# Exchanging rotary halves by ScalarE row copies instead of a TensorE permutation

**Profile.** One profiled execution on the slowest core, in us unless ns is written; L12 is line 12 of the kernel. 1 busy time (PEld: TensorE's weight loads), 2 busy tenths in 40 slices (PEclk: granted clock), 3 DMA queues, 4 the chain that ended last, 5 costly groups with the idle time before them and its releaser, 6 DMA issues.

```text
span 1774.1 us, 21987 instructions
## 1 busy us (share of the span) xinstructions
PE 1743.8 (98%) x8734; PEld 1460.2 (82%) x8734; DVE 1061.9 (60%) x1428; ACT 843.9 (48%) x1187; POOL 145.3 (8%) x140
## 2 busy tenths in 40 slices
PE   8999999999999999999999999999999999999997
PEld 6888888888898888888888888888888988888886
DVE  7887876654557534354597777666554664343545
ACT  7575655554445414131466755655544553232223
POOL 0111221111200000000001112111111000000000
PEclk9999999999999999999999999999999999999999
DMA  4221112122342222222321221122124222222222
GB/s 152 66 79 60 60 60 70 62 72 77 117 140 72 96 95 95 95 95 96 110 86 63 75 72 48 60 72 71 62 82 154 84 95 95 94 97 95 95 93 74
DMA packets 47638, 152.37 MB, mean 86 GB/s; under 512 B 5296, under 2 KB 9776, under 8 KB 47536
## 3 DMA queue, kind: packets, MB, share of 16 engines
q1 hardware_dynamic: 45520, 147.02, 25.2%
q10 hardware_dynamic: 2016, 3.94, 0.6%
HBM read 146.75 MB, written 4.19 MB: 85 GB/s over the span
## 4 chain that ended last, share of the span: by engine, by line
PE 90%; DVE 5%; ACT 3%; issue 1%; DMA 1%; SPq 0%; POOL 0%; ACTq 0%; DVEq 0%
PE bank L545 83%; PE bank L550 4%; PE bank L839 1%; PE bank L799 1%; DVE w_lo L1533 1%; DMA x<-in_x 1%; DVE hf L1580 0%; DVE x L1589 0%; ACT dn L1048 0%; ACT dn L1046 0%; PE bank L649 0%; ACT w_hi L991 0%; DVE of L1652 0%; PE bank L554 0%; ACT h_hi L1027 0%
## 5 line engine op out<-in xcount | busy, mean ns | idle before, releaser
L545 PE MATMUL bank<-h_hi,w_hi 128*128 128x512 f32 (+1 forms) x1224 | 478.1, 391 | 6.2 <-DVE h_lo L1568 4.1
L545 PE MATMUL bank<-h_hi,w_lo 128*128 128x512 f32 (+1 forms) x1224 | 473.2, 387 | 0.0
L545 PE MATMUL bank<-h_lo,w_hi 128*128 128x512 f32 (+1 forms) x1224 | 473.0, 386 | 0.0
L991 ACT ACTIVATE w_hi<-raw 128x1024 fp32r<-128x1024 f32 (+2 forms) x269 | 271.1, 1013 | 228.8 <-DMA raw<-in_w 228.4
L1533 DVE TENSOR_TENSOR w_lo<-raw,w_hi 128x1024 fp32r<-128x1024 f32 (+2 forms) x269 | 316.8, 1181 | 65.1 <-ACT w_hi L991 58.8
L545 PEld LDWEIGHTS bank<-h_hi,w_hi 128*128 128x128 f32 x1224 | 230.7, 189 | 56.5 <-issue 7.0
L545 PEld LDWEIGHTS bank<-h_hi,w_lo 128*128 128x128 f32 x1224 | 230.6, 188 | 46.9
L545 PEld LDWEIGHTS bank<-h_lo,w_hi 128*128 128x128 f32 x1224 | 230.7, 189 | 44.9 <-issue 1.4
L545 PE MATMUL bank<-u_hi,w_hi 128*128 128x512 f32 (+1 forms) x560 | 211.4, 377 | 0.0
L545 PE MATMUL bank<-u_hi,w_lo 128*128 128x512 f32 (+1 forms) x560 | 211.0, 377 | 0.0
L545 PE MATMUL bank<-u_lo,w_hi 128*128 128x512 f32 (+1 forms) x560 | 211.0, 377 | 0.0
(11 more groups left out here) (250 smaller groups left out, 2754.3 us busy)
## 6 DMA issues: line engine op xcount, KB each, us to landing
raw<-in_w SPq DMA_DIRECT2D x251, 512.0 KB, 3.3
x<-in_x SPq DMA_DIRECT2D x16, 256.0 KB, 3.7
side_raw<-in_w SPq DMA_DIRECT2D x6, 512.0 KB, 4.9
x_spill<-x ACTq DMA_DIRECT2D x8, 256.0 KB, 2.3
x<-x_spill SPq DMA_DIRECT2D x8, 256.0 KB, 3.3
out_y<-x SPq DMA_DIRECT2D x8, 256.0 KB, 2.2
raw<-in_w SPq DMA_DIRECT2D x8, 192.0 KB, 2.5
raw<-in_w SPq DMA_DIRECT2D x8, 128.0 KB, 2.4
```

The lines of the kernel that those rows point to most:

```text
L545: mm = pe.matmul(o, s, m, start=start and i == 0 and j == 0, stop=last and i == n - 1 and j == 2, skip_group_check=True)
L991: act.activation(chunk_in(gc, w_hi, side_hi)[:, 0:w], chunk_in(gc, raw, side_raw)[:, 0:w], ACT.Copy)\
```

**Starting point.**

| what | value |
| --- | --- |
| median of 3 runs | 1776.14 us (1775.68 to 1776.45) |
| profiled execution, its own time | 1775.92 us |
| its span in the profile | 1774.1 us |
| TensorE matmuls busy | 1743.8 us, 98%, 8734 instructions |
| VectorE busy | 1061.9 us, 60%, 1428 instructions |
| ScalarE busy | 843.9 us, 48%, 1187 instructions |
| GpSimd busy | 145.3 us, 8%, 140 instructions |
| chain that ended last | PE 90%, DVE 5%, ACT 3% |
| mean granted TensorE clock | 0.996 |

**Reference program.**

```python
def rope(x, positions):
    d = x.shape[-1]
    inv = 1.0 / (ROPE_THETA ** (jnp.arange(0, d, 2, dtype=jnp.float32) / d))
    ang = positions.astype(jnp.float32)[..., None] * inv
    cos = jnp.cos(ang)[:, :, None, :]
    sin = jnp.sin(ang)[:, :, None, :]
    xf = x.astype(jnp.float32)
    x1, x2 = xf[..., : d // 2], xf[..., d // 2:]
    return jnp.concatenate([x1 * cos - x2 * sin, x2 * cos + x1 * sin], axis=-1).astype(x.dtype)

def swa_branch(q, k, v, positions, sinks):
    ...
    q = rope(q.reshape(B, S, SWA_HEADS, SWA_HEAD_DIM), positions)
    k = rope(k.reshape(B, S, SWA_KV_HEADS, SWA_HEAD_DIM), positions)
    ...
    s = jnp.einsum('bnqkgd,bnskd->bnkgqs', qb, kb, preferred_element_type=jnp.float32) * SWA_HEAD_DIM ** -0.5
    ...
```

**Change tried.** The exchanged rows are written by four ScalarE copies of 32 rows out of the tile's bank into a float32 tile, `turned_rows`. The high and low parts of the tile, the rotations on TensorE and their signals are gone. VectorE multiplies the tile by the cosines only after the fourth copy, and takes the exchanged rows from `turned_rows` in place of the bank.

```diff
-                def rotate(n):
-                    pe.wait_ge(*rp_l(n + 1))
-                    if n:
-                        pe.wait_ge(*rot_used(n))
-                    pe.matmul(rot_bank[:, :], cst[:, SWAP, :], rp_hi[:, :], start=True, stop=False)
-                    pe.matmul(rot_bank[:, :], cst[:, SWAP, :], rp_lo[:, :], start=False, stop=True)\
-                      .then_inc(rot.sem, 1)
...
                 def rope(n, name, scale):
                     tile_ready(name)
                     if n:
-                        act.wait_ge(*rot(n))
-                    act.activation(rp_hi[:, :], tile_bank(name)[:, :], ACT.Copy, scale=scale).then_inc(rp_h.sem, 1)
+                        act.wait_ge(*rot_used(n))
+                    quarter = HEAD // 2
+                    for g in range(4):
+                        other = slice(quarter * (g ^ 1), quarter * (g ^ 1) + quarter)
+                        act.activation(turned_rows[quarter * g:quarter * (g + 1), :], tile_bank(name)[other, :], ACT.Copy,
+                                       scale=scale).then_inc(rp_turned.sem, 1)
...
                 def rope_in(n, name, scale):
-                    dve.wait_ge(*rp_h(n + 1))
-                    if n:
-                        dve.wait_ge(*rot(n))
-                    if scale == 1.0:
-                        dve.tensor_tensor(rp_lo[:, :], tile_bank(name)[:, :], rp_hi[:, :].bitcast(F32), ALU.subtract)\
-                           .then_inc(rp_l.sem, 1)
-                    else:
-                        dve.scalar_tensor_tensor(out=rp_lo[:, :], in0=tile_bank(name)[:, :], scalar=scale,
-                                                 in1=rp_hi[:, :].bitcast(F32), op0=ALU.mult, op1=ALU.subtract)\
-                           .then_inc(rp_l.sem, 1)
+                    dve.wait_ge(*rp_turned(4 * n + 4))
                     if n:
                         dve.wait_ge(*rpo_l(n))
                     dve.scalar_tensor_tensor(out=ra[:, :], in0=tile_bank(name)[:, :], scalar=scale, in1=cos_r,
                                              op0=ALU.mult, op1=ALU.mult).then_inc(free_of(name), 1)
 
                 def rope_turn(n, name, dst, hi):
-                    dve.wait_ge(*rot(n + 1))
                     if n:
                         dve.wait_ge(*rp_sum(n))
-                    dve.tensor_tensor(rb[:, :], rot_bank[:, :], sin_r, ALU.mult).then_inc(rot_used.sem, 1)
+                    dve.tensor_tensor(rb[:, :], turned_rows[:, :], sin_r, ALU.mult).then_inc(rot_used.sem, 1)
```

More of the change, by code:

```diff
@@ L283, in trunk @@
         rb = place("rb", [P, SEQ], F32, r1 + 16384 + 8192)
-        rp_hi = place("rp_hi", [P, SEQ], F32R, r1 + 16384 + 10240)
-        rp_lo = place("rp_lo", [P, SEQ], F32R, r1 + 16384 + 12288)
+        turned_rows = place("turned_rows", [P, SEQ], F32, r1 + 16384 + 10240)
         tables = [place(f"tt{i}", [P, SEQ], F32, r1 + 16384 + (10240, 12288, 2048)[i]) for i in range(3)]
@@ L356, in trunk @@
         trig_r = signal("trig_scaled", 2)
-        rp_h = signal("rope_in_hi", 5)
-        rp_l = signal("rope_in_lo", 5)
-        rot = signal("rotated", 5)
+        rp_turned = signal("rope_rows_turned", 20)
         rot_used = signal("rot_used", 5)
@@ L897, in _ @@
                             tile(("swa_vt",), h_hi, h_lo, None, between)
-                            rotate(0)
                     turn(("swa_v",), ("swa_vt",), vt_at(None))
-                    rotate(1)
                     tile(("swa_q", 1), h_hi, h_lo)
                     band_scores(0)
-                    rotate(2)
                     tile(("swa_q", 2), h_hi, h_lo)
@@ L916, in _ @@
                         band_shift(n + 1)
-                        if t < 2:
-                            rotate(t + 3)
                         if t + 1 < PAIRS:
```

**Forecast.** TensorE was taken to bound the kernel; per layer, 3.9 us of new waits against 2.9 us of removed work lost 1.0 us, 2 us in both layers, giving 1778 us, range 1772.5 to 1781.

**After the run.** Change in run time: +0.41%.

| | before | after |
| --- | --- | --- |
| median of 5 runs each | 1776.14 us | 1783.06 us |
| profiled execution's span | 1774.1 us | 1781.3 us |
| TensorE busy | 1743.8 us x8734 | 1742.3 us x8714 |
| VectorE busy | 1061.9 us | 1058.0 us |
| ScalarE busy | 843.9 us | 861.9 us |

The kernel became slower: the ratio is 1.0041, with a 95% interval of 1.0031 to 1.0052, or about 7 us.

A forecast was written before the change was run, and what follows sets the result against it.

The forecast's parts named there:

- The matmuls removed are worth 2.9 us in a layer, 5.7 us in both: On TensorE, ten matmuls of a layer go; five pairs at 0.5 to 0.85 us each were to save this.
- A copy of 32 rows costs as much as one of 128: On ScalarE, 0.53 to 0.58 us per copy; three added copies make the cosine product 0.9 to 1.0 us late, net.
- TensorE's wait for the first banded queries takes 0.8 us of what the first two rotations save: At the first banded queries, about 1.0 us saved meets a chain hardly 0.1 to 0.2 us earlier: 0.8 us lost.
- The late third tile adds 0.3 us to the fourth: At the fourth rotary tile, this added lateness makes GpSimd's reduction for the second band end 1.2 us later.
- At the second band's shift, where TensorE subtracts the largest score, it waits 2.2 us for the reduction behind the late search: The reduction ends 1.2 us later and TensorE arrives 1.0 us ahead, so it waits 2.2 us.
- The fifth tile's copies add 0.9 us: Before the second band's probabilities and sums, the copies add 0.9 us to TensorE's existing wait of 0.51 us.

**Why the prediction missed, though it forecast a small loss.**

The forecast was 1778 us, within 1772.5 to 1781; the kernel takes 1783.06 us against 1776.14 us. The main cause of the loss is the lateness of four ScalarE copies of 32 rows, 2.43 us where one copy of 128 rows took 0.58 us, in front of VectorE's cosine product. That product frees the tile's bank and stands ahead of the search for the band's largest score. With one copy of 128 rows in place of the four (the exchange of the halves left out) and nothing else altered, the kernel took 1770.58 us.

- *The matmuls removed are worth 2.9 us in a layer, 5.7 us in both.* Right. The kernel with one copy is 5.4 us faster than the old one, and in the changed one the matching instructions moved by 0.5 to 1.0 us at the rotations from the third tile on.
- *A copy of 32 rows costs as much as one of 128.* Right for one: 0.59 us each. But four in a row took 2.43 us, with 0.61 us from start to start, so they end 1.84 us later and not 1.6 to 1.7 us.
- *TensorE's wait for the first banded queries takes 0.8 us of what the first two rotations save.* Nearly right in size: it was all of it, about 1.0 us, as the scores began at the same distance from the reduction before them (within 0.1 us). But only 0.22 us of it was taken at the scores, where the wait grew from 0.30 to 0.52 us. TensorE had already waited 0.53 us for the bank that the second tile's product frees, a wait that the sum did not have.
- *The late third tile adds 0.3 us to the fourth.* Mis-sized. The fourth tile's copies began 1.3 us later: started 1048.98 us into the span before and 1055.48 us after, less the 5.2 us by which the layer began later. The third tile's product was 1.4 us late (1042.63 and 1049.20 us), and its last sum took 1.41 us in place of 1.05 us, next to GpSimd's reduction. The fourth tile's product was then 2.5 us late (1050.29 and 1057.94 us), not 1.2 us.
- *At the second band's shift, where TensorE subtracts the largest score, it waits 2.2 us for the reduction behind the late search.* This is the step that failed. A wait of that length came (2.35 us), but 2.8 us earlier, at the second output tile, for the bank that the fourth tile's product frees. The prediction followed the product only to the search behind it and did not ask who takes the bank. With a bank of its own for that output tile, TensorE waited 3.17 us for the reduction instead, and the kernel took 1786.60 us: the reduction was a second lock behind the first. That 2.35 us is near 2.2 us is luck. The wait was for another thing, the product was 2.5 us late and not 1.2, and another 0.7 us for the reduction did not show only because the work between the two ran at half speed.
- *The fifth tile's copies add 0.9 us.* Nearly right. The wait for the second band's values rose from 0.51 to 1.74 us, and the instructions there slipped by 1.3 us in both layers.
- *Left out: the clock.* This term was put at nothing without a reason. After the wait of 2.35 us the granted clock fell to 0.50 and TensorE lost 1.5 us in each layer (from the second output tile on, the distance grew by 1.5 us, of which 0.5 us came back where a rotation is gone); after the wait of 1.74 us it fell in the first layer too, for another 1.5 us. The sum priced waits by their length alone. The Trainium skill, in "TensorE: Matmul & The Clock Gate", section "What's actually happening", says that the engine's clock passes a gate whose default is the half rate and that activity opens it. The trace agrees: 0.43 us from matmul to matmul after the wait, 0.23 us ahead of it. With idle matmuls put into the two waits the clock stayed at 1.00 there and the kernel took 1780.97 us. Not all of the 4.5 us is net. At full clock TensorE waited 0.71 us more for the reduction in each layer, and the old kernel had a stretch at half speed at 1118 to 1122 us which the new one lacks, worth 1.4 us.

By layers, the forecast had a loss of 1.0 us in each; measured were 4.9 and 3.3 us, less the 1.4 us that came back. By the distances of matching instructions the new waits took about 4.9 us in each layer (1.0 to 1.1, 2.5 to 2.6 and 1.3 us) where the forecast had 3.9 us (0.8, 2.2 and 0.9 us), against about 3 us of removed work; the rest, 3.0 us in the first layer and 1.5 us in the second, is the half clock.

One way out was not tried: the product and the copies at the same time. Both read the same bank, and the Trainium skill, in "PSUM — Partial Sum Buffer", section "PSUM bank collisions raise a hardware error", says that two engines must not use one bank in the same 32 partitions at once; no run here shows it. With the product put ahead of the copies and a bank of its own for the output tile, the copies held TensorE up behind the second and fifth tiles (2.5 us for a bank, 1.3 us for the first banded queries and 3.1 us for the second band's values) and the kernel took 1786.79 us. The waits at the fourth tile were gone there, but TensorE was held by those waits and came to it later, so that run does not show that the order alone clears them.

**What to carry to other kernels.**

When an instruction comes later, list everything that waits for it: what its signal frees (a bank, a buffer), what stands behind it in its engine's order, and what that feeds. The first of those to be needed is the wait that shows, and taking it away uncovers the next. Price a new wait of TensorE of 2 us or so at its length and, where the clock may fall behind it, at up to 1.5 us more. A wait that vanishes at one place may have moved to an earlier one, so compare the times at which TensorE arrives as well. And splitting one instruction of a half idle engine into four is not free when the one behind it is nearly due: all of the added work was 18.0 us on an engine idle for half of the span, and 1.84 us of it, in front of the third, fourth and fifth tiles' products, made most of the loss.

**What the runs showed of the hardware.**

Four ScalarE copies of 32 rows and 512 columns, from rows to other rows, took 0.59 us each and began 0.61 us apart, so they did not overlap at all. The single copy of 128 rows began 0.53 us behind the 0.63 us instruction ahead of it, in the old kernel (1040.88 and 1041.41 us) as in that with one copy. The first of the four did not overlap either: it began 0.65 us behind a 0.63 us instruction (1046.08 and 1046.73 us) that does not touch the bank. The narrow shape or the change of rows may be the reason; no run here tells them apart.

Equal waits of TensorE were followed by a fall of the granted clock in one place and not in another. After 1.74 us it fell in the first layer of the changed kernel, after 1.73 us in the second it did not. After 2.35 us in the first layer it fell in the changed kernel, and did not in the one with one copy for the fifth tile only. A wait of 1.27 us for a later band's values stands in the old kernel, in the changed one and in the one with filled waits: behind it the clock fell in the old kernel (1118 us) and in the filled one (246 us), and did not in the changed one. So the length of a wait alone does not tell, and no run here shows what does. In the changed kernel the fall behind the bank's wait came after work had resumed: work from 178.78 us and the first slow matmul at 179.56 us in the first layer, 1058.78 and 1060.28 us in the second. With the product ahead of the copies it came within a wait, of 3.1 us to 1075.97 us: the clock of 1074 to 1076 us was 0.53. What is saved in one place can be lost to the clock in another.

Where VectorE's sum and GpSimd's reduction ran at the same time, the sum took 1.41 us for 0.69 us and the reduction 2.15 us for 1.78 us. In the old kernel, where they met otherwise, the sum took 1.05 us and the reduction its usual 1.78 us.
